# Hybrid decoder layer on eight cores: load phase as one list, pool rows from u transposed, small blocks spread, output tile 0 opened in both halves

## The edit

The order of the load phase becomes one list that TensorE and ScalarE both follow: both u units of block 4 before the third tile, the q units of block 4 further back, u and q units alternating with tiles. The constants are loaded in two parts, and the q and k weights are asked for later. `utok` no longer multiplies: it transposes the columns of u that ScalarE has already copied to SBUF (four float32 transposes for each group), with one more ScalarE copy for block 4, and stands inside the next run of za and mix units. In the heads the units of block 4 are spread between large units. Output tile 0 is opened with 12 matmuls in both halves, and both are finished at the end of step 55; `wo` parts 4 and 5 are loaded on other conditions. The last scaling of each output tile (dve_out_norm) comes one step later, behind the additions.

```diff
-def units_load(b):
-    first = [("sprev", 0), ("sprev", 1)] if b == 3 else []
-    return [("u", 0, b), ("u", 1, b)] + first + [("q", 0, b), ("q", 1, b)]
+def load_order():
+
+    tile = [[("tile", i) for i in range(2 + 4 * b, 6 + 4 * b)] for b in range(4)]
+    u = {b: [("u", 0, b), ("u", 1, b)] for b in BL}
+    q = {b: [("q", 0, b), ("q", 1, b)] for b in BL}
+    order = [("tile", 0), ("tile", 1), ("gate", 1)] + u[4] + tile[0] + tile[1][0:1]
+    order += [u[0][0], tile[1][1], u[0][1], tile[1][2], q[4][0], tile[1][3], q[4][1], tile[2][0]]
+    order += [u[1][0], tile[2][1], u[1][1], tile[2][2], q[0][0], tile[2][3], q[0][1], tile[3][0]]
+    order += [u[2][0], tile[3][1], u[2][1], tile[3][2], q[1][0], tile[3][3], q[1][1], ("gate", 17)]
+    return order + u[3] + [("sprev", 0), ("sprev", 1)] + q[2] + q[3]
 
 
 def units_u(g):
-    return [x for ib in range(2) for x in [("sprev", 2 * g + ib)] + [("u", 2 * g + ib, b) for b in BL]] + [("utok", g)]
+    return [x for ib in range(2) for x in [("sprev", 2 * g + ib)] + [("u", 2 * g + ib, b) for b in BL]]
 
 
 def units_c(g):
-    return [(x, 2 * g + ob, b) for ob in range(2) for b in BL for x in ("za", "mix")]
+    units = [(x, 2 * g + ob, b) for ob in range(2) for b in BL for x in ("za", "mix")]
+    return units[0:3] + [("utok", g + 1)] + units[3:] if g < 3 else units
 
 
 def units_fm(kinds, hd):
@@ -148,14 +156,15 @@
     r = 2 * h + 2
     o = [("o", r + dc, b) for dc in range(2) for b in range(4)] + [("o", r, 4), ("o", r + 1, 4)]
     z = [("z", r + dc, b) for dc in range(2) for b in range(4)] + [("z", r, 4), ("z", r + 1, 4)]
-    steps = [([], [o[0]])] + [([z[i]], [o[i + 1]]) for i in range(8)]
-    steps += [([z[8], o[9]], [z[9], ("k", r, 4), ("k", r + 1, 4)]), ([("q", r, 4), ("q", r + 1, 4)], [("q", r, 0)])]
-    big = [(x, r + dc, b) for b in range(3) for x in ("q", "k") for dc in range(2)][1:11]
+    k = [[("k", r + dc, b) for dc in range(2)] for b in BL]
+    q = [[("q", r + dc, b) for dc in range(2)] for b in BL]
+    steps = [([], [o[0]])] + [([z[i]], [o[i + 1]]) for i in range(7)]
+    steps += [([z[7]], [q[1][0]]), ([o[8], z[8]], [q[1][1]]), ([k[0][0], o[9]], [k[1][0]]), ([z[9], k[0][1]], [k[1][1]])]
     if h < 2:
-        return steps + [([big[2 * i]], [big[2 * i + 1]]) for i in range(5)]
+        return steps + [([q[2][0]], [q[2][1]]), ([k[2][0]], [k[2][1]]), ([q[0][0], q[3][0]], [q[3][1]]), ([q[0][1]], [k[3][0]])]
     v3 = [("v3", ct) for ct in range(18)]
-    steps += [([big[2 * i]], [big[2 * i + 1]] + v3[2 * i:2 * i + 2]) for i in range(3)]
-    return steps + [([big[6]], v3[6:11]), (v3[11:12], v3[12:18])]
+    steps += [([q[0][0], q[0][1]], v3[0:5]), (v3[5:7], v3[7:11]), (v3[11:13], v3[13:18])]
+    return steps + [(q[2], k[2])]
 
 
 def fill(h, t):
@@ -170,10 +179,12 @@
         if t == 1:
             return [("q", 6, 2)], [("q", 7, 2), ("q", 6, 3)]
         if t == 2:
-            return [("q", 7, 3)], [("nout",)]
+            return [("q", 7, 3)], []
         if t == 3:
-            return [], [("out", 0, 0)]
-        return ([("out", t - 4, 0)] if t > 4 else []), [("out", t - 4, 1)]
+            return [("nout",)], [("out", 0, 0)]
+        if t == 4:
+            return [("out", 0, 1)], []
+        return [("out", t - 4, 0)], [("out", t - 4, 1)]
...
-        kblk = [sb(f"kblk{i}", [128, 4, 256], BF16) for i in range(2)]
+        reg_k = sb("reg_k", [128, 1024])
...
+        cv = Carve(reg_k, 1024)
+        u_s = [cv.get([128, 128]) for _ in range(2)]
...
-            load_x(sp, 0)
-            sp.dma_start(out=cst[:], in_=consts[:, :]).then_inc(*land("const"))
-            for i in range(1, 6):
+            sp.dma_start(out=cst[:, 0:C_CM], in_=consts[:, 0:C_CM]).then_inc(*land("const"))
+            for i in range(6):
                 load_x(sp, i)
+            sp.dma_start(out=cst[:, C_CM:C_N], in_=consts[:, C_CM:C_N]).then_inc(*land("masks"))
...
             for i in range(18):
+                if i == 1:
+                    dve_xnT(dve, 1)
                 if i < 17:
                     dve_xb(dve, i + 1)
-                dve_xnT(dve, i)
+                if i != 1:
+                    dve_xnT(dve, i)
...
-            wt = wslot[W_SLOT[("u", g)]]
-            w_ready(pe, "u", g)
+            for ib in range(2):
+                for b in BL:
+                    pe.wait_ge(*is_free(("u", 2 * g + ib, b)))
             bank = pe_claim(pe, ("utok", g))
-            for k in range(8):
-                pe.matmul(out=ps[:, bank, 0:256], lhsT=xnT[:, k, CS:CS + 128], rhs=wt[:, k, :], start=(k == 0), stop=(k == 7))
-            for k in range(8):
-                ins = pe.matmul(out=ps[0:15, bank, 256:512], lhsT=xnT[:, k, TP - 15:TP], rhs=wt[:, k, :], start=(k == 0), stop=(k == 7))
+            for ib in range(2):
+                u = u_[ib]
+                pe.transpose(out=ps[:, bank, 128 * ib:128 * ib + 128], in_=u_s[ib][:], identity=identf)
+                ins = pe.transpose(out=ps[0:15, bank, 256 + 128 * ib:384 + 128 * ib], in_=u[:, UP0 + 1 + TP:UP0 + 16 + TP], identity=identf)
             ins.then_inc(*tick("pe_utok", g))
...
                 act.activation(out=u[:, UP0:UP0 + 16], in_=ps[:, bank, 0:16], func=AF.Copy)
+                act.activation(out=u_s[cb % 2][:], in_=ps[:, bank, 16:144], func=AF.Copy)
                 act.activation(out=snew(u), in_=ps[:, bank, 16:144].rearrange("p (b r) -> p b r", r=8), func=AF.Copy).then_inc(*freed(("u", cb, b)))
...
         def pe_out(pe, j, half):
             bank = pe_claim(pe, ("out", j, half))
             c0 = out_col(j)
-            for ic in range(12 if j == 0 and half == 0 else 16):
+            for ic in range(16 if j > 0 else 12):
                 if j == 0 and half == 0 and ic % 2 == 0:
                     pe.wait_ge(*due(f"w{WO_SLOT[ic // 2]}", "wo", ic // 2))
                 if half == 0 and ic == 14:
@@ -1306,21 +1324,21 @@
                 wt = wslot[WO_SLOT[ic // 2]][:].rearrange("p k c -> p (k c)")
                 o0 = 1024 * (ic % 2) + 512 * half
                 ins = pe.matmul(out=ps[:, bank, :], lhsT=yT[:, ic, c0:c0 + 128], rhs=wt[:, o0:o0 + 512], start=(ic == 0), stop=(ic == 15))
-            if j > 0 or half > 0:
+            if j > 0:
                 ins.then_inc(*tick("pe_out", j, half))
 
-        def pe_out_rest(pe):
-
-            bank = bank_of[("out", 0, 0)]
+        def pe_out_rest(pe, half):
+
+            bank = bank_of[("out", 0, half)]
             for ic in range(12, 16):
-                if ic % 2 == 0:
+                if half == 0 and ic % 2 == 0:
                     pe.wait_ge(*due(f"w{WO_SLOT[ic // 2]}", "wo", ic // 2))
-                if ic == 14:
+                if half == 0 and ic == 14:
                     pe.wait_ge(*is_free(("ph", 3, 1)))
                 wt = wslot[WO_SLOT[ic // 2]][:].rearrange("p k c -> p (k c)")
-                o0 = 1024 * (ic % 2)
+                o0 = 1024 * (ic % 2) + 512 * half
                 ins = pe.matmul(out=ps[:, bank, :], lhsT=yT[:, ic, 0:128], rhs=wt[:, o0:o0 + 512], start=False, stop=(ic == 15))
-            ins.then_inc(*tick("pe_out", 0, 0))
+            ins.then_inc(*tick("pe_out", 0, half))
...
-            pe_tile(pe, 0)
-            pe_tile(pe, 1)
-            pe_gate(pe, 0)
-            pe_gate(pe, 1)
-            pe_tile(pe, 2)
-            for b in BL:
-                for i, u in enumerate(units_load(b)):
-                    pe_unit(pe, u)
-                    j = 3 + 4 * BL.index(b) + i
-                    if j < 18:
-                        pe_tile(pe, j)
-                        pe_gate(pe, j - 1)
-                    if j == 17:
-                        pe_gate(pe, 17)
+            for x in load_order():
+                if x[0] == "tile":
+                    pe_tile(pe, x[1])
+                    if x[1] not in (0, 2):
+                        pe_gate(pe, x[1] - 1)
+                elif x[0] == "gate":
+                    pe_gate(pe, x[1])
+                else:
+                    pe_unit(pe, x)
...
+                if s == 55:
+                    pe_out_rest(pe, 0)
+                    pe_out_rest(pe, 1)
...
-            for j in range(6):
+            act.wait_ge(*due("dve_const", "half"))
+            act.activation(out=junk[:, 0:1], in_=mhalf[:], func=AF.Square).then_inc(*tick("act_first"))
+            for j in range(3):
                 act_tile(act, j)
-            for b in BL:
-                for i, u in enumerate(units_load(b)):
-                    act_unit(act, u)
-                    j = 6 + 4 * BL.index(b) + i
-                    if j < 18:
-                        act_tile(act, j)
+            for x in load_order():
+                if x[0] == "tile":
+                    if x[1] + 3 < 18:
+                        act_tile(act, x[1] + 3)
+                elif x[0] != "gate":
+                    act_unit(act, x)
...
-                for use in fill_of(s - 1)[1] if s >= 1 else []:
+                if s == 56:
+                    dve_out_add(dve, 0, 0)
```

(58 more changed lines are left out.)

## What the kernel has to compute

```python
def mixer_layer(h, pool_prev, pos0, mlstm_run, norm_w, w_in, b_if, w_pool, pool_scale, mhln_w, w_out):
    xn = rms_norm(h, norm_w)
    proj = xn @ w_in                                   # 1024 -> 7176
    u_a, z_a, q, k, v, o, z_b, i_pre, f_pre = jnp.split(proj, cuts, axis=-1)
    pooled, pool_rows = causal_multiscale_pool(u_a, pool_prev, pos0)   # trailing means, windows 2/4/8/16
    mixed = jnp.einsum('btgc,gcd->btgd', pooled.reshape(B, T, 4, 256), w_pool)
    y_a = mixed * pool_scale * jax.nn.silu(z_a)
    state, ht = mlstm_run(qh, kh, vh, ig, lf)          # 4 heads of 256, chunked matrix memory
    y_b = layer_norm(ht) * mhln_w * jax.nn.sigmoid(o) * jax.nn.silu(z_b)
    y = jnp.concatenate([y_a, y_b], axis=-1) @ w_out   # 2048 -> 1024
    return h + y, pool_rows, state
# outputs: rms_norm(h + y) * normf_w, the last 15 rows of u (pool_rows), C, n and m of every sequence
```

## Baseline

| view | value |
|---|---|
| TensorE (PE) busy | 681.2 us, 93% of the span |
| VectorE (DVE), ScalarE (ACT), GpSimd (POOL) busy | 403.7, 349.9, 118.8 us |
| chain that ended last | PE 85%, issue 4%, DMA 4%, DVE 3%, ACT 2% |
| 0 to 28 us | PE busy 9.41 us, DMA engines busy 0.90 of the time |
| 28 to 58 us | PE busy 28.32 us, DMA engines busy 0.96 of the time |
| 700 to 710 us | PE busy 9.00 us |
| mean granted TensorE clock | 0.986 of full speed |

### Profiler output for the unedited kernel

The page is one execution under the profiler, slowest core; times in us unless marked ns, Lnnn a source line. Parts: engine busy times, 40 slices in busy tenths (PEclk is TensorE's granted clock), DMA queues, the critical chain, the costliest instruction groups (busy, mean ns, idle before and its releaser), DMA issues.

```text
span 730.0 us, 15763 instructions; the slowest of 8 cores (722.1 to 730.0 us)
## 1 busy us (share of the span) xinstructions
PE 681.2 (93%) x4401; PEld 390.6 (54%) x4401; DVE 403.7 (55%) x942; ACT 349.9 (48%) x748; POOL 118.8 (16%) x320
## 2 busy tenths in 40 slices
PE   1899999999999999899998999998999699999995
PEld 0655555544544566665565665666675344444542
DVE  2773727338273366555565664665435446666653
ACT  2653433323232566565665665665654434444321
POOL 2550000000000111211211221221212112111120
PEclk9999999999999999999999999999999899999999
DMA  8999321011314633392294563574636966755422
GB/s 187 308 195 149 63 45 30 1 30 30 59 33 105 116 112 99 81 186 85 72 205 115 104 151 88 93 182 102 138 89 130 189 192 202 201 191 177 166 96 109
DMA packets 70931, 89.55 MB, mean 123 GB/s; under 512 B 24094, under 2 KB 59042, under 8 KB 70834
## 3 DMA queue, kind: packets, MB, share of 16 engines
q1 hardware_dynamic: 65378, 69.13, 33.7%
q0 software_dynamic: 5472, 19.42, 17.0%
HBM read 75.83 MB, written 27.85 MB: 142 GB/s over the span
## 4 chain that ended last, share of the span: by engine, by line
PE 85%; issue 4%; DMA 4%; DVE 3%; ACT 2%; POOL 0%; DVEq 0%; SPq 0%; ACTq 0%; POOLq 0%
PE ps L685 46%; PE ps L1308 16%; PE ps L986 5%; DMA yT<-xp 2%; PE ps L969 2%; PE ps L1150 2%; PE ps L1140 2%; PE ps L705 2%; PE ps L1189 2%; PE ps L1193 2%; DMA wslot<-wo 2%; PE ps L1257 1%; PE ps L1138 1%; PE ps L1049 1%; PE ps L553 1%
## 5 line engine op out<-in xcount | busy, mean ns | idle before, releaser
L685 PE MATMUL ps<-xnT,wslot 128*128 128x512 bf16 (+2 forms) x1920 | 385.9, 350 | 6.3 <-ACT reg_t L835 3.9
L685 PEld LDWEIGHTS ps<-xnT,wslot 128*128 128x128 bf16 x1920 | 169.5, 99 | 165.4 <-issue 9.2
L1308 PE MATMUL ps<-wslot,yT 128*128 128x512 bf16 x556 | 123.3, 380 | 1.0 <-DVE xnT L1338 1.0
L1233 POOL TENSOR_TENSOR stt<-stt,mhalf 128x1 f32<-128x1 f32 x68 | 37.4, 549 | 351.1 <-DVE stt L1226 351.1
L1215 DVE BATCH_NORM_STATS2 stt<-ps 128x6 f32<-128x256 f32 x68 | 29.2, 430 | 105.8 <-PE ps L1140 105.8
L1308 PEld LDWEIGHTS ps<-wslot,yT 128*128 128x128 bf16 x556 | 53.4, 98 | 63.2 <-issue 1.9
L1173 ACT ACTIVATE reg_a<-reg_a 128x514 bf16<-128x514 f32 x64 | 40.2, 628 | 59.4 <-DVE reg_a L1163 59.3
L902 DVE SCALAR_TENSOR_TENSOR yT<-ps,cst,yT 128x512 bf16<-128x512 f32 (+1 forms) x40 | 26.5, 670 | 61.7 <-ACT yT L810 59.9
L986 PE MATMUL ps<-wslot,xnT 128*128 128x256 bf16 (+1 forms) x432 | 56.0, 272 | 0.8 <-ACT kT L819 0.3
L1338 DVE TENSOR_TENSOR xnT<-ps,xnT 128x512 f32<-128x512 f32 x34 | 23.3, 688 | 50.8 <-PE ps L1308 46.1
L986 PEld LDWEIGHTS ps<-wslot,xnT 128*128 128x128 bf16 (+1 forms) x432 | 41.4, 97 | 16.1 <-issue 1.8
(11 more groups left out here) (175 smaller groups left out, 834.3 us busy)
## 6 DMA issues: line engine op xcount, KB each, us to landing
reg_a<-sC SPq DMA_DIRECT2D x64, 256.0 KB, 3.6
C_sample<-reg_a SPq DMA_DIRECT2D x64, 256.0 KB, 2.3
wslot<-wi POOLq DMA_DIRECT2D x28, 512.0 KB, 8.4
yT<-xp SPq DMA_DIRECT2D x16, 512.0 KB, 9.7
xnT<-xp SPq DMA_DIRECT2D x16, 512.0 KB, 4.8
y_prompt<-xnT SPq DMA_DIRECT2D x16, 512.0 KB, 3.3
wslot<-wo POOLq DMA_DIRECT2D x8, 512.0 KB, 10.8
C_prompt<-reg_a SPq DMA_DIRECT2D x4, 256.0 KB, 3.0
```

The lines of the kernel that those rows point to most:

```text
L685: ins = pe.matmul(out=ps[:, bank, 0:n], lhsT=wt[:, k, f0:f0 + 128], rhs=xnT[:, k, c0:c0 + n], start=(k == 0), stop=(k == 7))
L1233: pool.tensor_tensor(out=s[:, 11:12], in0=s[:, 10:11], in1=mhalf[:, :], op=ALU.pow).then_inc(*tick("pool_pow", i))
L1308: ins = pe.matmul(out=ps[:, bank, :], lhsT=yT[:, ic, c0:c0 + 128], rhs=wt[:, o0:o0 + 512], start=(ic == 0), stop=(ic == 15))
```

## Expected

TensorE was taken to bound the kernel, busy for 681 of 730 us. The terms summed to 19.5 us; with 3 us taken back, 16.5 us remained, giving 714.2 us, with a range of 707 to 722 us.

## Timing with the edit

The kernel now needs 2.5% less time.

The kernel now takes 711.4 us (median of 4 runs, 711.24 to 712.43) against 730.4 us before. The ratio is 0.975, 95% interval 0.973 to 0.977, so the change takes off 2.5%, about 19 us. On a second chip the ratio was 0.974 (0.972 to 0.976), with 710.5 us. The range of the forecast holds both. In some executions of either kernel the cores of one die run several per cent slower; all times and ratios here leave those out.

The account below looks back on a forecast made before the run.

Parts of the forecast that it names:

- the order of the small units in the heads: Ends of heads 0 to 2: spreading the small units gives back under half of some 14 us, 5.5 us.
- the 14 us that it had counted there: Ends of heads 0 to 2: TensorE idle for 2.8, 3.2 and 2.9 us, plus clock loss of 1.8 us each.
- 1.8 us a head from a mean of 0.97: Three 60 us stretches at the ends of heads 0 to 2: mean clock 0.97 costs another 1.8 us each.
- utok, put at 5.5 us: 64 matmuls, busy 8.3 us, give way to 16 float32 transposes, about 2.9 us: about 5.5 us off.
- 3 us back for such meetings: Pool mixes and heads: TensorE arrives sooner and meets VectorE, so 3 us are taken back from the sum.
- The opening of output tile 0, put at 6 us: Output start: twelve matmuls and the rest of step 55 fill most of a 5.4 us wo wait, clock stays up: 6 us.
- The later scalings, put at 1 us: Near 700 us in the output phase: scaling later removes a wait of 1 us.
- The load phase, put at 1.5 us: Transfer engines are 0.90 to 0.96 busy; the new order gains only what later q weights leave to x tiles: 1.5 us.

## Afterwards

### Why the forecast was right, and where it was off

The forecast was 714 us (707 to 722) and faster; the kernel took 711.4 us. Its frame was right: TensorE sets the time, and what it no longer does or waits for comes off the end. One of its terms was too small, two were too large, and one does not show. That the number came within 3 us of the measured one is in part luck, as the errors cancel.

**The main cause of the 19 us is the order of the small units in the heads, which was put at 5.5 us and is worth about 8.6 us.** Two runs show it from both sides: with the old order put back into the changed kernel it took 718.3 us (ratio to before 0.986, where the whole change has 0.974 to 0.975), and the kernel before with the new order alone took 721.1 against 729.1 us, ratio 0.988 (0.986 to 0.990, which is 7 to 10 us). The requests for two wo parts moved with the order in both. Before, at the end of each of the heads 0 to 2, the short matmul groups of block 4 stood together. TensorE before, end of head 0 (start us, busy us, then the idle time before and its releaser):

```profile
290.56 0.27 PE L1138 MATMUL ps<-reg_a 128*128 128x257 bf16 x1 [0.69 <-ACT reg_a L1250]
...
295.76 0.61 PE L685 MATMUL ps<-xnT,wslot 128*128 128x128 bf16 x8 [1.25 <-ACT reg_t L835]
297.00 2.08 PE L685 MATMUL ps<-xnT,wslot 128*128 128x144 bf16 x16 [0.64 <-ACT reg_a L1032]
298.88 0.42 PE L1138 MATMUL ps<-reg_a 128*128 128x257 bf16 x1
299.09 0.64 PE L1140 MATMUL ps<-reg_a,qT 128*128 128x257 bf16 x2
```

Each group of eight short matmuls is over in 0.6 us, sooner than ScalarE frees the banks of the steps before (an h at L1250, an o unit at L835, a v unit at L1032). After three such waits the groups at 298.9 us take 0.42 and 0.64 us where they otherwise take 0.27 and 0.38: TensorE was at the lower of its two clock levels (1.2 instead of 2.4 GHz) for 3.4 us. The same place after the change:

```profile
293.92 1.11 PE L701 MATMUL ps<-xnT,wslot 128*128 128x144 bf16 x16
295.17 1.03 PE L1004 MATMUL ps<-wslot,xnT 128*128 128x256 bf16 x8
296.14 0.27 PE L1067 MATMUL ps<-qT,kT 128*128 128x128 bf16 x2
296.38 1.89 PE L701 MATMUL ps<-xnT,wslot 128*128 128x512 bf16 x8
298.10 0.27 PE L1156 MATMUL ps<-reg_a 128*128 128x257 bf16 x1
```

A unit of 512 columns (1.89 us) now follows the short ones and covers ScalarE. Over the three heads, waits before and after:

```profile
PE ps L685 <- ACT reg_t L835: 3.7, 3, 1.2
PE ps L1138 <- ACT reg_a L1250: 2.1, 3, 0.7
PE ps L685 <- ACT reg_a L1032: 1.9, 3, 0.6
PE ps L1049 <- DVE yT L1265: 0.9, 3, 0.3
```

```profile
PE ps L1067 <- DVE yT L1283: 3.7, 6, 1.1
```

The 7.7 us of waits for ScalarE are gone to the last line; in their place the scores wait 2.8 us longer for VectorE. The three stretches went from 325.0 to 315.3 us: 4.7 us are idle time (10.0 to 5.3 us, the gaps between matmuls, on the slowest cores), 3.6 us are the clock (a core of the kernel before whose clock stayed up took 100.4 us for the first stretch, the others 101.6, so 1.2 us each time), and 1.4 us are left over. The step of the forecast that was off is that spreading the small units gives back under half of the 14 us that it had counted there: it gave back about two thirds. It also priced the clock at 1.8 us a head from a mean of 0.97, where the two kinds of cores show 1.2.

**The clock.** In the kernel before no single wait of TensorE ahead of the fall was longer than 1.25 us. The same three waits, of 0.69, 1.25 and 0.64 us, stood at the end of each head on all eight cores, and in each head the clock fell on six of them. The Trainium skill, page "TensorE: Matmul & The Clock Gate", section "A second HAM failure mode: psum-queue depth-cycling", describes this kind of loss: frequent micro-idles between groups of matmuls, as PSUM banks are cycled, make the clock go back and forth. The trace agrees in kind, here with short groups of 128 and 144 columns, though two of eight cores kept their clock at the same waits. With the old order alone put back the slowest core had a mean clock of 0.993, with the whole change 0.998.

**utok, put at 5.5 us, gave 4.5.** With the matmuls of utok put back the kernel took 714.1 us (ratio 0.980), and the stretches from the last tile of x to the heads grew by 4.5 us. The forecast took 8.3 us off and put 2.9 us back, both from busy times of single lines. Start to start, one group of utok held TensorE before and after for:

```profile
66.20 1.04 PE L715 MATMUL ps<-wslot,xnT 128*128 128x256 bf16 x8
67.16 1.04 PE L717 MATMUL ps<-wslot,xnT 128*15 128x256 bf16 x8
68.14 0.49 PE L685 MATMUL ps<-xnT,wslot 128*128 128x144 bf16 x5
```

```profile
67.11 0.27 PE L733 MATMUL ps<-cst,reg_k 128*128 128x128 f32 x1
67.22 0.27 PE L734 MATMUL ps<-cst,reg_a 128*15 128x128 f32 x1
...
67.55 0.35 PE L701 MATMUL ps<-xnT,wslot 128*128 128x144 bf16 x3
```

That is 1.94 us against 0.44 us, so 1.5 us for each of the four groups and 6.0 us in all, slightly more than the 5.5 us of the forecast. Of these 1.5 us come back between the last tile of x and the first pool mix, some 0.8 us of it as idle time at the gate matmuls, where TensorE now reaches the VectorE steps too early. The forecast had taken 3 us back for such meetings, at the pool mixes and in the heads. The meeting is real, but half as dear and at the gates: the wait of 0.55 us at the last pool mix is the same in all three kernels.

**The opening of output tile 0, put at 6 us, is worth 1 to 3 us when it alone is put back, and works in a second way that the forecast missed.** The forecast read a 5.4 us wait for the wo part, and the half clock behind it, on the slowest core. On the other seven that step took 4.3 to 5.6 us from the first output matmul to the rest of tile 0, against 9.5 us. With the old opening put back the kernel took 712.4 us (711.2 to 714.2). In its profiled execution, the fastest of four, the longest wait for the wo part was 2.3 us, and no core fell to half clock there; whether one did in the slower ones is open. The output phase did shrink by 6.8 us on the core that was the slowest before (146.4 to 139.6 us), close to the 7 us that the forecast had for the opening and the later scalings together; but it shrank by 2.9 us in the median.

Two other cores of the kernel before were nearly as long there (145.2 and 145.4 us) with a wo wait of 0.8 to 1.7 us only. VectorE and then TensorE on one of them (core 5):

```profile
579.65 0.69 DVE L1338 TENSOR_TENSOR xnT<-ps,xnT 128x512 f32<-128x512 f32 x1 [3.02 <-DMA xnT<-xp]
580.25 0.34 DVE L1064 SCALAR_TENSOR_TENSOR reg_a<-ps,EX,cst 128x128 bf16<-128x128 f32 x1
```

```profile
580.85 0.27 PE L1257 MATMUL ps<-ident,reg_a 128*128 128x128 bf16 x2 [2.60 <-DVE reg_a L1064]
```

The addition of tile 0 stood in step 55, ahead of the mask step L1064 of the memory, and x had not landed yet: VectorE waited 3.0 us for it, TensorE 2.6 us behind VectorE, and half clock followed. The wait for x is there on six of eight cores before (0.9 to 3.4 us), and on all eight both in the kernel before with the new head order alone and in the changed kernel with the old opening; with the new opening, where the additions stand in step 56, it is on none. The price of the new opening is a wait of its own, at 567.4 us after:

```profile
PE ps L1326 <- DVE xnT L1356: 1.4, 1, 1.4
```

Both halves of tile 0 end together, and tile 1 waits until VectorE has added them and freed a bank.

**The later scalings, put at 1 us, are worth 1 us in the trace.** The wait near 700 us (L1308 for L1338, 1.0 us) is on all cores of the kernel before with the new head order alone, which keeps the old scalings, and on none of the kernel with the old opening put back, which has the later ones. The scalings were not run by themselves.

**The load phase, put at 1.5 us, gave nothing that the time shows.** With the old order of the load phase put back the kernel took 710.6 us (ratio 0.975). The new list does start u units earlier, and idle time before the last gate matmul of a tile is 16.7 us with it and 19.6 us with the old order put back (medians). But one more unit (1.7 us) is left for later, TensorE waits 1.2 us for the q weights that are now asked for later, and the work that was moved forward fell into the time in which TensorE is slow:

```profile
24.75 1.01 PE L567 MATMUL ps<-ident,yT 128*128 128x128 bf16 x8 [0.41 <-DVE yT L538]
25.78 0.35 PE L576 MATMUL ps<-wg,xnT 128*128 128x8 bf16 x8
25.99 2.89 PE L701 MATMUL ps<-xnT,wslot 128*128 128x512 bf16 x8
28.72 0.61 PE L567 MATMUL ps<-ident,yT 128*128 128x128 bf16 x8
...
33.06 0.61 PE L701 MATMUL ps<-xnT,wslot 128*128 128x128 bf16 x8 [1.18 <-DMA wslot<-wi]
```

Eight transposes take 1.01 us before 28 us and 0.61 after it, and the first large unit takes 2.89 us where all later ones take 1.89. The kernel before turned to full speed at 25 to 28 us on its eight cores, the changed one at 28 to 31 us.

In sum, with the terms as the runs give them: heads 8.6, utok 4.5, opening 1 to 3, scalings 1, load phase 0. That is 15 to 17 of the 19 us; the other 2 to 4 were not isolated. Against the forecast of 16.5 us, the heads and the 3 us taken back were too cautious by some 5 us together, the opening and the load phase too generous by 4.5 to 6.5 us, and the 2 to 4 us have no term: this is how the sum came so near.

Part of what is missing lies in the output phase. In the kernel before with the new head order alone it had half clock on six of eight cores and took 143.6 us in the median and 146.4 us on the slowest core, against 139.6 us after the change; there the opening and the scalings together still had 4.1 to 6.8 us to give. With the old opening in the changed kernel it took 140.5 us and had no half clock in the profiled execution. x landed later in the first (waits up to 3.9 us against 2.3), and the two ran on different chips, so why it did stays open.

### What to carry to other kernels

Short matmul groups that each need a bank from another engine should not stand side by side: put a long group behind each, so that the engine that frees the banks is covered. A wait is priced by its length and by what the clock does after it, so look at the granted clock of every stretch on every core, not only at the waits. An instruction that waits for a transfer holds up all that its engine has behind it: put it after the steps that others wait for. A stall read on the slowest core may belong to that core alone; before it goes into a sum, compare the same step on the other seven. Price matmuls that go or come from start to start in the timeline: busy times of two lines whose matmuls alternate count the overlap twice.

### What the runs showed of the hardware

- Waits of TensorE of 0.69, 1.25 and 0.64 us within 7 us were followed by 3.4 us at half clock on six of eight cores in head 0 of the kernel before. With the old order put back into the changed kernel they were on three of eight cores, so the outcome isn't set by the waits alone. Each fall cost 1.2 us.
- At the start TensorE ran at half speed until 25 to 31 us although the profile prints a granted clock of 1.00 there on nearly every core: 1.01 against 0.61 us for eight transposes. The printed clock of the first stretch can't be taken at its word; the durations can.
- Float32 transposes of 128 columns, each 0.27 us long in the trace, started 0.11 us apart between projections: four held TensorE for 0.44 us.
